# A two-layer diffusion backbone step: gate blocks, weight splits and one pair of modulation loads in another order

### What is the reference?

```python
def layer(x, mod, p, latent, ckv_ctx, krope_ctx, hf0, hb0):      # two of them; one prompt, one sample
    sh1, sc1, g1, sh2, sc2, g2 = jnp.split(mod, N_MOD, axis=-1)  # mod = silu(c) @ w_mod + b_mod
    h = rms_norm(x, p["g_pre_mix"]) * (1.0 + sc1) + sh1
    y, ckv, krope, hf, hb = mixer(h, p, latent, ckv_ctx, krope_ctx, hf0, hb0)
    x = x + g1 * rms_norm(y, p["g_post_mix"])
    h = rms_norm(x, p["g_pre_ffn"]) * (1.0 + sc2) + sh2
    return x + g2 * rms_norm(swiglu(h, p), p["g_post_ffn"]), ckv, krope, hf, hb

def mixer(h, p, latent, ckv_ctx, krope_ctx, hf0, hb0):
    proj = h @ p["w_in"]          # q latent, kv latent, rotary key, lru_x, lru_gate, merge
    ...
    y_mla = attend(q, k, v) @ p["w_o_mla"]
    xc = centred_conv(lru_x, p["conv_w"], p["conv_b"])
    hf_seq, hf = rg_lru_direction(xc, ...)   # sigmoid gates from 8 diagonal blocks, then a scan
    hb_seq, hb = rg_lru_direction(xc, ...)   # the same backwards
    y_lru = ((hf_seq + hb_seq) * gelu(lru_gate)) @ p["w_o_lru"]
    return (gates[..., :D] * y_mla + gates[..., D:] * y_lru) @ p["w_out"], ckv, k_rope, hf, hb
```

### Which lines change?

It moves the four gate blocks within qk (places 5, 11, 17, 23 become 9, 13, 20, 25). On ScalarE gg1's first piece and the first half of gates1 get places of their own in the coefficients of the first half, and the second half of gates1 comes one gate later. On VectorE the scans of chunks 0, 2 and 3 come one weight piece earlier, and the pieces of gg1 and gates1 are named one by one. In the list of loads, the third and fourth quarter of modulation row 5 (hosted by ol1) come right after ol1's last piece, no longer after om0's first piece.

```diff
--- before.py
+++ after.py
@@ -100,10 +100,8 @@
             if (job, i) in SUM_AT:
                 r, q = SUM_AT[job, i]
                 loads.append(Load(("sum", r), 2, 512, False, [("rows", "w_mod", 2 * q, 2, r * 512, 512, 0)]))
-            if job in HOSTED and (i == 0 or i == 3 and job != "ol1"):
+            if job in HOSTED and i in (0, 3):
                 mod(HOSTED[job], (0, 1) if i < 3 else (2, 3))
-            if (job, i) == ("om0", 0):
-                mod(HOSTED["ol1"], (2, 3))
             if i in (0, 2) and gates_after is not None:
                 gates(gates_after, i // 2)
             k0 += kc
@@ -961,7 +959,7 @@
                         nc.tensor.transpose(bank("outs", 3)[:, NA:NA + NB], rows_b[0:NB, :], ident[0:NB, 0:NB]
                                             ).then_inc(*PE.step("par_next"))
 
-                split_job("qk", hh, hl, between=gates_between(0, (5, 11, 17, 23)))
+                split_job("qk", hh, hl, between=gates_between(0, (9, 13, 20, 25)))
                 split_job("kr", hh, hl, groups=[slice(0, P), slice(160 - P, 160)])
                 split_job("gg0", hh, hl)
                 split_job("gg1", hh, hl, between=gates_between(1, (5, 11, 17, 23)))
@@ -1380,12 +1378,12 @@
                 for c in range(4):
                     latents(c)
                 highs("gg0", 0)
-                lru_coefficients(0, {1: ("gg0", 1), 3: ("gg0", 2), 5: ("gg0", 3), 7: ("gates1", 0)})
+                lru_coefficients(0, {1: ("gg0", 1), 3: ("gg0", 2), 5: ("gg0", 3), 7: ("gg1", 0), 9: ("gates1", 0)})
                 for c in range(4):
                     ac.wait_ge(*at(PE, "gg0", c))
                     nc.scalar.activation(ybuf[:, c, :], bank("gg0", c)[:, 0:T], ACT.Copy).then_inc(*AC.step("gate_input", c))
                 highs("gg1", 1)
-                lru_gates(1, (("gates1", 1), ("gates1", 1), ("gg1", 3), ("m2a", 0)))
+                lru_gates(1, (("gg1", 2), ("gates1", 1), ("gg1", 3), ("m2a", 0)))
                 for c in range(4):
                     ac.wait_ge(*at(AC, "gate_input", c))
                     nc.scalar.activation(ybuf[:, c, :], ybuf[:, c, :], ACT.Gelu_apprx_tanh).then_inc(*AC.step("gelu", c))
@@ -1865,22 +1863,24 @@
                 squared_roots(0)
                 lows("gg0", 1)
                 squared_roots(1)
+                scans(0, 0)
                 lows("gg0", 2)
-                scans(0, 0)
                 squared_roots(2)
                 lows("gg0", 3)
                 scans(1, 1)
                 squared_roots(3)
+                lows("gg1", 0)
+                scans(2, 2)
                 lows("gates1", 0)
-                scans(2, 2)
+                scans(3, 3)
                 lows("gg1", 1)
-                scans(3, 3)
 
                 gated(4)
                 xc_low(6)
-                lows("gates1", 1)
+                lows("gg1", 2)
                 gated(5)
                 xc_low(7)
+                lows("gates1", 1)
                 gated(6)
                 lows("gg1", 3)
                 gated(7)
```

### What did one profiled run look like?

How to read it: one execution, slowest core, us unless ns; L and a number is a source line. 1 busy time by engine, 2 the same in 40 slices (tenths; PEclk the granted TensorE clock), 3 DMA queues, 4 the chain that set the end, 5 groups by cost and what they waited for, 6 DMA issues and landing times.

```text
span 1313.4 us, 20006 instructions
## 1 busy us (share of the span) xinstructions
PE 1280.8 (98%) x7691; PEld 1179.6 (90%) x7691; DVE 813.0 (62%) x1410; ACT 662.4 (50%) x1173; POOL 18.2 (1%) x38
## 2 busy tenths in 40 slices
PE   5999999999999999999999999999999999999998
PEld 4899999978889999998789999998897899999886
DVE  2697584764768877743367785747566785444424
ACT  4479873754454323342265888547444533333322
POOL 0000000200000000000000000002000000000000
PEclk8999999999989999999999999999999999999999
DMA  9545645333426766534325455463324464444431
GB/s 336 189 121 172 203 135 198 109 101 113 144 89 189 225 208 209 158 124 154 110 65 161 134 166 176 146 213 113 113 63 147 125 217 129 128 129 129 164 108 66
DMA packets 135058, 196.21 MB, mean 149 GB/s; under 512 B 9730, under 2 KB 68268, under 8 KB 134964
## 3 DMA queue, kind: packets, MB, share of 16 engines
q1 hardware_dynamic: 134964, 194.94, 46.4%
HBM read 193.03 MB, written 1.88 MB: 148 GB/s over the span
## 4 chain that ended last, share of the span: by engine, by line
PE 86%; ACT 5%; DVE 5%; issue 2%; DMA 1%; SPq 1%; DVEq 0%; ACTq 0%
PE bank L671 18%; PE bank L678 18%; PE bank L679 18%; PE bank L766 5%; PE bank L764 5%; PE bank L765 5%; PE bank L710 2%; ACT sq L1190 2%; DVE weight_low L1558 2%; PE bank L631 1%; ACT weight_high L1182 1%; PE bank L1056 1%; PE bank L1080 1%; PE bank L746 1%; PE bank L1065 1%
## 5 line engine op out<-in xcount | busy, mean ns | idle before, releaser
L678 PE MATMUL bank<-act_low,weight_high 128*128 128x384 f32 x1440 | 487.1, 338 | 1.9 <-DVE act_low L1672 1.3
L679 PE MATMUL bank<-act_high,weight_low 128*128 128x384 f32 x1440 | 482.6, 335 | 0.0
L1558 DVE TENSOR_TENSOR weight_low<-raw,weight_high 128x1024 fp32r<-128x1024 f32 (+5 forms) x282 | 319.1, 1152 | 175.9 <-ACT weight_high L1182 175.3
L1182 ACT ACTIVATE weight_high<-raw 128x1024 fp32r<-128x1024 f32 (+5 forms) x282 | 273.3, 995 | 246.2 <-PE bank L766 77.2
L671 PE MATMUL bank<-act_high,weight_high 128*128 128x384 f32 x1440 | 316.8, 340 | 1.8 <-DVE t L1662 1.8
L678 PEld LDWEIGHTS bank<-act_low,weight_high 128*128 128x128 f32 x1440 | 271.4, 188 | 8.1 <-issue 4.9
L679 PEld LDWEIGHTS bank<-act_high,weight_low 128*128 128x128 f32 x1440 | 271.2, 188 | 0.0
L671 PEld LDWEIGHTS bank<-act_high,weight_high 128*128 128x128 f32 x1440 | 253.4, 189 | 8.4 <-issue 5.7
L764 PE MATMUL bank<-weight_high,hid_high 128*128 128x512 f32 x264 | 104.4, 395 | 0.0
L766 PE MATMUL bank<-weight_high,hid_low 128*128 128x512 f32 x264 | 102.8, 389 | 0.0
L765 PE MATMUL bank<-weight_low,hid_high 128*128 128x512 f32 x264 | 102.8, 389 | 0.0
(11 more groups left out here) (238 smaller groups left out, 1551.0 us busy)
## 6 DMA issues: line engine op xcount, KB each, us to landing
raw<-in_w_ffn_in SPq DMA_DIRECT2D x176, 256.0 KB, 3.7
mod_weight<-in_w_mod SPq DMA_DIRECT2D x80, 512.0 KB, 4.7
raw<-in_w_in SPq DMA_DIRECT2D x72, 512.0 KB, 4.4
raw<-in_w_ffn_out SPq DMA_DIRECT2D x44, 512.0 KB, 3.7
first_mod<-in_w_mod SPq DMA_DIRECT2D x4, 2048.0 KB, 14.3
raw<-in_w_o_lru SPq DMA_DIRECT2D x16, 512.0 KB, 3.8
raw<-in_w_out SPq DMA_DIRECT2D x16, 512.0 KB, 3.8
raw<-in_w_o_mla SPq DMA_DIRECT2D x8, 512.0 KB, 4.8
```

The source lines that it names most:

```text
L678: nc.tensor.matmul(o, view[0][:, kk, cols], low[:, k, :], start=False, stop=False)
L679: ins = nc.tensor.matmul(o, view[1][:, kk, cols], high[:, k, :], start=False, stop=k == total - 1)
L1182: nc.scalar.activation(high, w, ACT.Copy).then_inc(*AC.step())
L1558: nc.vector.tensor_tensor(low, w, high.bitcast(F), ALU.subtract).then_inc(*VE.step())
```

### How long did it take before?

| what | us |
|---|---|
| median of 3 runs (1312.46 to 1315.17) | 1313.18 |
| profiled execution, its own time | 1315.17 |
| its span in the trace | 1313.4 |
| TensorE busy | 1280.8 (98%) |
| VectorE busy / ScalarE busy | 813.0 (62%) / 662.4 (50%) |
| TensorE waiting for a low part of a weight (L678 <- DVE L1558), whole run, 2 times | 0.6 |
| ScalarE waiting for TensorE before the query latents (L1376), first layer | 1.47 |
| 32 modulation products on TensorE (L710), one place in the chain of waits | 1.01 |

### What happened to the run time?

Run time went up by 1.3%.

The kernel with the change takes 1329.93 us (median of 4 runs, 1329.58 to 1332.02); the kernel before, timed beside it, 1312.82 us. The ratio is 1.013, with a 95% interval of 1.0112 to 1.0147: 17.1 us slower. The profiled execution took 1329.25 us with a span of 1327.5 us; the profiled execution of before was the slowest of its runs (1315.17 us), so the two spans differ by 14.1 us only.

What follows compares the result with a forecast made beforehand. TensorE was taken to set the time, if VectorE and ScalarE, working in order, deliver weights and gate inputs in time. Sum: 1313.2 + 7 (gate part) + 3 (attention part) = 1323 us, range 1315 to 1328.

Steps and rivals of the forecast that it cites:

- gate part: From qk to gg1, VectorE's reordered scans and later gate blocks delay weights: some 3.5 us a layer, 7 for both.
- Waits of about 1.4, 1.6 and 0.9 us a layer: TensorE waits at gg0's third weight split, gg1's first gate block, and the second gates1 split, respectively.
- The third wait: The second gates1 split, moved behind gated(5) on VectorE, was said to cost about 0.9 us a layer.
- The lateness from the moved gate blocks: Later gate blocks in qk use up ScalarE's 1.47 us of idle time and push everything about 1.1 us more.
- The attention part: om0's first weight queues behind modulation loads and lands late for ScalarE: 1.6 us a layer, 3 for both.
- slack: In attention, about 1 us was allowed between om0's late first weight and the cost.
- the landing: om0's first weight, behind loads that can't start before 299.19, lands near 304.5 us; ScalarE wants it at 302.16.

### Why was the prediction right on the way and short on the size?

The forecast was 1323 us, 10 us slower, in a range of 1315 to 1328. The kernel took 1329.93 us, 17.1 us more than before and above the range.

**The main cause.** Weights reach TensorE too late at two kinds of place, in both layers. In the gate part VectorE computes scans of 3.84 us ahead of weight splits that TensorE wants first, and the second half of the gate weights gates1 is split one gate later; the change without its modulation loads took 7.05 us more than before. In attention the first piece of om0's weights is loaded behind modulation rows that cannot start before TensorE has used the rows ahead of them; that move alone took 7.5 us more.

**What bounds the kernel: right.** It was said that TensorE sets the time, and that what counts is whether VectorE and ScalarE, working in order, deliver in time. The busy times of VectorE and ScalarE hardly changed (813.0 to 813.7 and 662.4 to 661.8 us); all the loss shows as waits and a lower clock on TensorE.

**The gate part: right in cause; that the sum fits so well is partly luck.** Waits of about 1.4, 1.6 and 0.9 us a layer were forecast; 1.18, 1.59 and 0.98 were measured, and 7.05 us in all for 7. But that figure is uncertain by about 2 us to either side, and between two groups of modulation products that enclose this part the profile of the same run shows 4.24 us a layer lost, 8.5 in all. The third wait was laid to VectorE's order alone; ScalarE's new place for the same weights counts as well, as VectorE stands idle until ScalarE has made their high part (ended at 142.36 us in the kernel after, split begun at 142.40). The lateness from the moved gate blocks was put at 1.1 us a layer; with the places alone changed, the wait at gg1's first piece grew from 0.31 to 1.31 us.

**The attention part: the term that was mis-sized.** The first piece of om0's weights, queued behind two modulation quarters, was said to land 2.3 us late, of which about 1 us of slack would be hidden; the cost was put at 1.6 us a layer (these figures themselves give 1.3), 3 in all, and it measured 7.5 us alone. The path was right; the landing was put too early, and the clock stood at nothing.

- The landing. It was estimated at 304.5 us, 2.3 us after ScalarE wants the piece at 302.16. With the loads alone changed, ScalarE could begin at 305.80, 3.6 us after, and had waited 3.52 us. The trace of the kernel before held this price: the first of three weight pieces that it issues behind the same two quarters, at 300.18 us, landed 5.7 us later, at 305.9. Near 304.5 it was the second quarter itself that landed (issued at about 299.7, 4.8 us earlier). The DMA issues of that place in the kernel before (size, median time to landing):

```profile
raw<-in_w_o_mla SPq DMA_DIRECT2D x3, 512.0 KB, 5.7
mod_weight<-in_w_mod SPq DMA_DIRECT2D x2, 512.0 KB, 4.4
```

With one modulation quarter (0.5 MB) less ahead, the wait was 2.26 us: 1.26 us for 0.5 MB, close to what the 389 to 406 GB/s of this stretch give. The Trainium skill, on the page "DMA: Bandwidth & Descriptors", section "Queues, rings and completion order", says that each DMA engine consumes the descriptors of a ring in order. This case agrees: with one of the two quarters no longer ahead of it, the piece came 1.26 us sooner.

- The clock. The slack was put at 1 us and is 1.1 to 1.2: ScalarE's waits of 3.52 and 2.26 us became 2.41 and 1.03 us of idle time on TensorE. But with the loads alone changed, after 2.41 us of idle time (1.38 and 1.03, with 0.5 us of work between; 2.71 in the second layer) the granted clock fell to a mean of 0.53 over the next 3.5 us, in both layers; after 1.03 us, with one quarter less ahead, it stayed at 1.00 in both. In the whole change the stretch between ol1's two groups of modulation products, which holds the stall, grew by 4.55 us in the layer with the fall and by 2.71 in the one without, for idle times of 2.51 and 2.28 us: beyond the idle time 2.04 against 0.43, so the fall costs about 1.6 us each time. The Trainium skill, "TensorE: Matmul & The Clock Gate", part 1, describes a clock of two levels that goes by how busy the engine has been. The traces agree in so far as these falls came right behind the longer idle time; why 2.51 us brought one in the whole change and 2.28 us did not stays open.

Both together turn 2 x 1.6 us into 7.5. Between the same groups in ol1 the loads alone cost 4.42 and 4.77 us, of which 2.41 and 2.71 are idle time and about 1.6 each the low clock; that makes 9.2 us. In the profiles 2.4 us of it came back elsewhere (the spans differ by 6.8 us), where the clock had been lower in the kernel before.

**The range: too narrow at the top.** It allowed for the gate part or for the landing being off, but not for a second price behind the stall.

**Still open.** The two parts alone add up to 14.5 us, the whole takes 17.1. The ratios' intervals, about 2 us to either side, allow a plain sum. At the changed places the profiles show nothing that the parts cost more together: the gate part lost 8.5 us alone and 8.6 in the whole, attention 9.2 alone and 7.3 in the whole, as the clock fell there in one layer only. Where the other 1.3 us of the 17.1 lie was not settled.

### What carries over to other kernels?

On a strictly ordered engine, ask of each piece of long work that is moved which weight split now stands behind it, and compare that split's new end with the first use; here it gave each of the three waits of the gate part within about 0.2 us. For a transfer that is queued behind others, count everything ahead in the queue and the release that the first of them waits for, or read the landing of a transfer that already stands in such a place, and compare the landing with the moment at which the consumer asks. And where the wait becomes idle time of TensorE, price it both with the clock at full speed and with a fall behind it: with 1.3 us more of waiting in each layer, 1.8 us became 7.5.

### What did the runs show of the hardware?

The idle time that the profile shows before a matmul is less than what the wait costs. In the kernel after, at the first wait of the gate part (117.55 us), matmuls start 0.17 us apart but are drawn 0.33 us long, so the idle time of 1.18 us begins 0.16 us late; and the next start comes 0.28 us after the first one, 0.11 us more than usual. That wait costs some 0.27 us beyond what is shown. A change that turns one wait into three pays this twice, about 0.5 us; in each layer 3.44 us more of idle time is shown and 4.28 us is lost, so 0.3 us of the difference is not traced.

The clock also falls at the seam ahead of the feed-forward jobs, and not alike in each profile: before, the mean granted clock of 374 to 396 us is 0.84, after, 1.00.

```profile
374.00:396.00 22.00, 19.12 (x103) 18.07 (x102) 15.56 (x28) 13.19 (x33) 0.00 (x0) 0.84 0.33 106
```

```profile
374.00:396.00 22.00, 19.13 (x104) 16.61 (x103) 12.82 (x22) 16.03 (x47) 0.00 (x0) 1.00 0.11 34
```

So one profile's span is a poor measure of 2 us, and the distance between two instructions that both kernels run, on either side of the place in question, a better one.
